# A layer boundary in a fused two-block network: the last weight halves of an output product run latent rows first, and its norm runs as two chains

**Profile.** One profiled execution on the slowest core, in us unless ns is written; L12 is line 12 of the kernel. 1 busy time (PEld: TensorE's weight loads), 2 busy tenths in 40 slices (PEclk: granted clock), 3 DMA queues, 4 the chain that ended last, 5 costly groups with the idle time before them and its releaser, 6 DMA issues.

```text
span 2146.7 us, 35432 instructions
## 1 busy us (share of the span) xinstructions
PE 2118.3 (99%) x14994; PEld 1933.1 (90%) x14994; DVE 1428.8 (67%) x2066; ACT 901.3 (42%) x1069; POOL 18.7 (1%) x36
## 2 busy tenths in 40 slices
PE   9999999999999999999999999999999999999998
PEld 8998999999989989999899768888788879999996
DVE  5556878675566557876865777887666456665665
ACT  4334465343344334474434352222444344443442
POOL 0000000000000000000000000000000000000000
PEclk9999999999999999999999999999999999999999
DMA  9555555576566554546566422222212232332331
GB/s 369 212 186 193 197 196 202 217 268 230 186 256 252 211 191 181 191 187 216 220 242 211 187 99 79 79 79 79 79 40 79 89 118 79 119 118 79 119 118 59
DMA packets 29021, 349.56 MB, mean 163 GB/s; under 512 B 3008, under 2 KB 5440, under 8 KB 8384
## 3 DMA queue, kind: packets, MB, share of 16 engines
q1 hardware_dynamic: 24688, 313.42, 39.7%
q0 software_dynamic: 4176, 33.89, 4.1%
HBM read 346.24 MB, written 1.05 MB: 162 GB/s over the span
## 4 chain that ended last, share of the span: by engine, by line
PE 92%; DVE 4%; ACT 2%; DVEq 1%; issue 1%; ACTq 0%; DMA 0%; SPq 0%
PE banks L794 13%; PE banks L789 12%; PE banks L790 12%; PE banks L942 12%; PE banks L1030 8%; PE banks L1105 6%; PE banks L1106 6%; PE banks L1109 6%; PE banks L1124 2%; PE banks L1120 2%; PE banks L1121 2%; PE banks L1302 2%; PE banks L1303 2%; PE banks L1301 2%; PE banks L806 2%; PE banks L898 1%
## 5 line engine op out<-in xcount | busy, mean ns | idle before, releaser
L2142 DVE TENSOR_TENSOR w_lo<-ring,w_hi 128x2048 fp32r<-128x2048 f32 x290 | 661.8, 2289 | 391.1 <-ACT w_hi L1551 385.1
L1551 ACT ACTIVATE w_hi<-ring 128x2048 fp32r<-128x2048 f32 x289 | 553.9, 1917 | 675.4 <-PE banks L794 449.9
L789 PE MATMUL banks<-x_hi,w_hi 128*128 128x256 f32 x2112 | 498.0, 278 | 0.5 <-ACT w_hi L1551 0.5
L790 PE MATMUL banks<-x_lo,w_hi 128*128 128x256 f32 x2112 | 496.9, 277 | 0.0
L789 PEld LDWEIGHTS banks<-x_hi,w_hi 128*128 128x128 f32 x2112 | 397.3, 188 | 1.5 <-issue 1.5
L790 PEld LDWEIGHTS banks<-x_lo,w_hi 128*128 128x128 f32 x2112 | 397.5, 188 | 0.0
L794 PE MATMUL banks<-x_hi,w_lo 128*128 128x256 f32 x2112 | 285.2, 278 | 0.9 <-DVE w_lo L2142 0.9
L794 PEld LDWEIGHTS banks<-x_hi,w_lo 128*128 128x128 f32 x2112 | 261.3, 188 | 1.3 <-DVE w_lo L2142 1.3
L1105 PE MATMUL banks<-x_hi,w_hi 128*128 128x512 f32 (+1 forms) x656 | 231.6, 366 | 0.0
L1106 PE MATMUL banks<-x_lo,w_hi 128*128 128x512 f32 (+1 forms) x656 | 224.8, 356 | 0.0
L1588 ACT ACTIVATE arena<-banks 128x512 f32<-128x512 f32 (+5 forms) x178 | 79.8, 471 | 283.1 <-PE banks L1109 164.0
(11 more groups left out here) (381 smaller groups left out, 2810.4 us busy)
## 6 DMA issues: line engine op xcount, KB each, us to landing
ring<-weights SPq DMA_DIRECT2D x147, 2048.0 KB, 7.8
arena<-mods POOLq DMA_DIRECT2D x11, 2048.0 KB, 11.4
bcast<-lnrows POOLq DMA_DIRECT2D x12, 512.0 KB, 5.2
ring<-weights SPq DMA_DIRECT2D x2, 1024.0 KB, 9.0
filt_sb<-filt POOLq DMA_DIRECT2D x2, 609.0 KB, 20.3
xrow<-x SPq DMA_DIRECT2D x2, 512.0 KB, 4.3
arena<-hy_consts POOLq DMA_DIRECT2D x1, 1024.0 KB, 11.6
xrow<-ctx_rows POOLq DMA_DIRECT2D x1, 1024.0 KB, 5.7
```

What stands on the lines that cost most here:

```text
L789: nc.tensor.matmul(out, hi[:, k, t * P:(t + 1) * P], x_h[:, k, :], start=k == 0, stop=False)
L790: nc.tensor.matmul(out, hi[:, k, t * P:(t + 1) * P], x_l[:, k, :], start=False, stop=False)
L1551: nc.scalar.activation(hi, raw, ACT.Copy).then_inc(w_hi_done, 1)
L2142: v.tensor_tensor(lo, raw, hi.bitcast(F32), ALU.subtract).then_inc(w_lo_done, 1)
```

**Timings so far.**

- time, median of 3 runs (lowest to highest): 2145.42 us (2143.98 to 2148.63)
- span of the profiled execution: 2146.7 us
- PE busy over the span: 2118.3 us (99%)
- DVE, ACT busy over the span: 1428.8 us (67%), 901.3 us (42%)
- 1742 to 1782 us: PE, DVE, ACT busy, of 40.00 us: 34.94, 27.42, 26.05 us
- granted PE clock from 1742 to 1782 us, and over 1782 to 1811 us: 0.91, 1.00
- PE busy from 1782 to 1811 us, of 29.00 us: 27.68 us

**Task.**

```python
def second_block(...):
    ...
    for layer in range(DEPTH):
        ...
        h_lat = rms_norm(x_lat, g_pre[layer]) * (1 + sc_l[:, None]) + sh_l[:, None]
        h_ctx = rms_norm(x_ctx, g_pre[layer]) * (1 + sc_c) + sh_c
        if layer % 2 == 0:
            y_lat, y_ctx = even_mixer(...)     # ends in: concat([hy*silu(g), att*silu(g)]) @ w_out   (2048 x 1024)
        else:
            y_lat, y_ctx = odd_mixer(...)      # begins in: h @ w_in -> q, k, v, o, z, gates
        x_lat = x_lat + ga_l[:, None] * rms_norm(y_lat, g_post[layer])
        if need_ctx:
            x_ctx = x_ctx + ga_c * rms_norm(y_ctx, g_post[layer])
    return x_lat

def rms_norm(x, g):
    y = xf * lax.rsqrt(jnp.mean(xf * xf, axis=-1, keepdims=True) + NORM_EPS)
    return y * g
```

**Patch.** The halves (3, 0) and (3, 1) of the output product now run as: half 0 with tiles 0 and 1, half 1 with tiles 0 and 1, half 0 with tiles 2 and 3, half 1 with tiles 2 and 3. `post` runs for the latent tiles ahead of `segment(0)`, and for the context tiles behind it. On ACT and DVE the weight half `qkv, 0, 0` is split behind the latent chain. On PE, `mod_columns(8)` moves behind the queries and the latent keys, and two value tiles instead of none stand ahead of `turn_segment(1)`; behind it, one fewer stands ahead of the gate columns and one fewer behind the transposed gates.

```diff
--- before.py
+++ after.py
@@ -1330,6 +1330,32 @@
                 out_half("even_y", "ey", j, side, lambda k, rows_: mixt_hi[:, k, rows_],
                          lambda k, rows_: mixt_lo[:, k, rows_], 4, lambda h, r: (h, r),
                          lambda k: pe.wait_ge(S2["mix_split"], k + 1))
+
+            def even_last():
+
+                halves = [HALF_OF[DEPTH, "ey", 3, side] for side in range(2)]
+                for tiles in ((0, 1), (2, 3)):
+                    for side, n in enumerate(halves):
+                        _, hi, lo = half_views(n)
+                        if tiles[0] == 0:
+                            hi_ready(n)
+                            lo_ready(n)
+                        for r in tiles:
+                            rows_, bank = slice(r * P, (r + 1) * P), plan["even_y"]["y", 1, r][0]
+                            for low in (False, True):
+                                for u in range(4):
+                                    k = KT + 4 * side + u
+                                    if low:
+                                        mm = nc.tensor.matmul(banks[:, bank, :], mixt_hi[:, k, rows_], lo[:, u, :],
+                                                              start=False, stop=k == 2 * KT - 1)
+                                        continue
+                                    for part_ in (mixt_hi, mixt_lo):
+                                        nc.tensor.matmul(banks[:, bank, :], part_[:, k, rows_], hi[:, u, :],
+                                                         start=False, stop=False)
+                            if side:
+                                mm.then_inc(full[bank], 1)
+                        if tiles[0] and side == 0:
+                            mm.then_inc(w_used, 1)
 
             for t in range(2):
                 b = take(pe, 0, "kv", "k", t)
@@ -1369,13 +1395,13 @@
                 turn_weights(h, (2,))
             even_half(0, 1)
             attend(Q_HEADS - 1)
-            for j in (1, 2, 3):
+            for j in (1, 2):
                 for side in range(2):
                     even_half(j, side)
+            even_last()
 
             mod_row(8, 0)
             turn_segment(0)
-            mod_columns(8)
             pe.wait_ge(S2["gw_split"], 1)
 
             def gate_columns(b, w):
@@ -1422,8 +1448,10 @@
             queries(0)
             keys_bank, first_keys = take(pe, 0, "ml", "k"), HALF_OF[DEPTH, "qkv", 0, 0]
             tile_t(banks[:, keys_bank, 0:SEQ], first_keys, 1, SEQ)
+            mod_columns(8)
+            for r in range(RT):
+                value_tile(0, r)
             turn_segment(1)
-            value_tile(0, 0)
             gate_columns(gates_bank, 1).then_inc(full[gates_bank], 1)
             tile_t(banks[:, keys_bank, SEQ:ROWS], first_keys, 1, SEQ, SEQ).then_inc(full[keys_bank], 1)
             pe.wait_ge(S2["gate_in"], 1)
@@ -1431,7 +1459,7 @@
             for j in range(4):
                 mm = nc.tensor.transpose(banks[:, b, j * P:(j + 1) * P], g_all[:, j * P:(j + 1) * P], ident)
             mm.then_inc(full[b], 1)
-            for r in range(1, 4):
+            for r in range(RT, 4):
                 value_tile(0, r)
             pe.wait_ge(S2["gate_log"], 1)
             b = take(pe, 0, "odd", "gq")
@@ -1884,8 +1912,8 @@
                     b = filled(act, 0, seg, "y", *key(h, r))
                     copy(q_j, banks[:, b, :], S2["post_ss"], ACT.Square, accum_out=rs[:, 16 + 2 * r + h:17 + 2 * r + h])
                     A.drain()
-                    if (seg, h, r) == ("even_y", 1, 1):
-                        dev_copy(rs[:, 12:14], rs[:, 24:26], 2)
+                    if (seg, h) == ("even_y", 1) and r % 2:
+                        dev_copy(rs[:, 12:14], rs[:, 24:26], (2, 4)[r // 2])
 
             for j in range(3):
                 for side in range(0 if j else 1, 2):
@@ -1894,7 +1922,6 @@
                     act.wait_ge(S2["gw_in"], 16)
                     copy(gw_hi[:], gw[:], S2["gw_hi"])
                     squares("even_y", 0, range(4), lambda h, r: (h, r))
-            after(DEPTH, "ey", 3, 0)
             copy(floor[:, 0:1], ones[:, 0:1], None, ACT.Sqrt)
 
             def row_squares(r):
@@ -1902,12 +1929,11 @@
                 copy(z[:, 1, :], xrow[:, r, :], S2["ssq_done"], ACT.Square, accum_out=rs[:, r:r + 1])
                 A.drain()
 
-            squares("even_y", 1, range(3), lambda h, r: (h, r))
+            squares("even_y", 1, range(RT), lambda h, r: (h, r))
             row_squares(0)
-            squares("even_y", 1, (3,), lambda h, r: (h, r))
             row_squares(1)
-            mod_copy(8)
-            dev_copy(rs[:, 12:16], rs[:, 24:28], 3)
+            after(DEPTH, "ey", 3, 0)
+            dev_copy(rs[:, 14:16], rs[:, 26:28], 3)
             act.wait_ge(S2["root_x"], 2)
             copy(yrow[:, 0, :], xrow[:, 0, :], S2["row_act"], scale=rs[:, 6:7])
             act.wait_ge(S2["gain_done"], 2)
@@ -1927,6 +1953,8 @@
                     copy(x2_his[1][:, 2 * q:2 * q + 2, cols_], xts[1][:, 2 * q:2 * q + 2, cols_], S2["x2_hi"])
 
             segment(0)
+            mod_copy(8)
+            squares("even_y", 1, range(RT, 2 * RT), lambda h, r: (h, r))
             for r in (2, 3):
                 row_squares(r)
             after(DEPTH, "ey", 3, 1)
@@ -2705,38 +2733,31 @@
                     dve.wait_ge(S2["post_ss"], 8 * layer + h * tiles + r + 1)
                     v.tensor_tensor(yrow[:, r, h * 512:(h + 1) * 512], banks[:, b, :],
                                     bcast[:, r // RT, h * 512:(h + 1) * 512], ALU.mult)
-
-            def post(seg, tiles, key, layer):
-
-
-                for p in range(tiles // 2):
-                    for r in (2 * p, 2 * p + 1):
-                        b = plan[seg]["y", *key(1, r)][0]
-                        dve.wait_ge(S2["post_ss"], 8 * layer + tiles + r + 1)
-                        v.tensor_tensor(yrow[:, r, 512:1024], banks[:, b, :], bcast[:, r // RT, 512:1024], ALU.mult)
-                    ss = rs[:, 16 + 4 * p:20 + 4 * p].rearrange("p (r h) -> p r h", h=2)
-                    mean, y = rs[:, 24:26], rs[:, 4:6]
-                    v.tensor_tensor(mean, ss[:, :, 0], ss[:, :, 1], ALU.add)
-                    v.drain()
-                    for r in (2 * p, 2 * p + 1):
-                        for h in range(2):
-                            dve.sem_inc(free[plan[seg]["y", *key(h, r)][0]], 1)
-                    v.tensor_scalar(mean, mean, 1.0 / D, 4 * NORM_EPS, ALU.mult, ALU.add)
-                    if p:
-                        dve.wait_ge(S2["ssq_done"], 6)
-                        v.tensor_scalar(rs[:, 26:28], rs[:, 0:2], 1.0 / D, NORM_EPS, ALU.mult, ALU.add)
-                        v.drain()
-                        root_of(rs[:, 4:8], rs[:, 24:28], rs[:, 12:16], rs[:, 8:12], 3)
-                        v.drain().then_inc(S2["root_x"], 1)
-                        v.tensor_scalar(yrow[:, 1, :], xrow[:, 1, :], rs[:, 7:8], None, ALU.mult)\
-                            .then_inc(S2["row_dve"], 1)
-                    else:
-                        v.drain()
-                        root_of(y, mean, rs[:, 12:14], rs[:, 14:16], 2)
-                    for j in range(2):
-                        r = 2 * p + j
-                        v.scalar_tensor_tensor(xrow[:, r, :], yrow[:, r, :], y[:, j:j + 1], xrow[:, r, :], ALU.mult,
-                                               ALU.add).then_inc(S2["post_done"], 1)
+                if layer == 0:
+                    v.drain()
+                    for r in range(tiles):
+                        dve.sem_inc(free[plan[seg]["y", *key(h, r)][0]], 1)
+
+            def post(p):
+
+
+                for r in (2 * p, 2 * p + 1):
+                    b = plan["even_y"]["y", 1, r][0]
+                    dve.wait_ge(S2["post_ss"], 4 + r + 1)
+                    v.tensor_tensor(yrow[:, r, 512:1024], banks[:, b, :], bcast[:, r // RT, 512:1024], ALU.mult)
+                ss = rs[:, 16 + 4 * p:20 + 4 * p].rearrange("p (r h) -> p r h", h=2)
+                mean, y = rs[:, 24:26], rs[:, 4:6]
+                v.tensor_tensor(mean, ss[:, :, 0], ss[:, :, 1], ALU.add)
+                v.drain()
+                for r in (2 * p, 2 * p + 1):
+                    dve.sem_inc(free[plan["even_y"]["y", 1, r][0]], 1)
+                v.tensor_scalar(mean, mean, 1.0 / D, 4 * NORM_EPS, ALU.mult, ALU.add)
+                v.drain()
+                root_of(y, mean, rs[:, 12:14], rs[:, 8:10], (2, 4)[p])
+                for j in range(2):
+                    r = 2 * p + j
+                    v.scalar_tensor_tensor(xrow[:, r, :], yrow[:, r, :], y[:, j:j + 1], xrow[:, r, :], ALU.mult,
+                                           ALU.add).then_inc(S2["post_done"], 1)
 
             for j in range(3):
                 for side in range(0 if j else 1, 2):
@@ -2745,8 +2766,14 @@
                     dve.wait_ge(S2["gw_hi"], 1)
```

(9 more changed lines are left out.)

**Effect.** The kernel needs nearly the same time, 0.43% more.

The changed kernel takes 2155.35 us (median of 20 runs, 2147.95 to 2162.2) where the kernel before takes 2145.34 us on the same chips (20 runs, 2138.91 to 2152.49). The ratio is 1.0043 with a 95% interval of 1.0032 to 1.0053: by it the change costs 9.2 us (6.9 to 11.4). The two medians lie 10.0 us apart, inside that interval.

The account below looks back on a forecast made before the run. PE was taken to bound the kernel. The gate transposes' delay of 4.6 us, passed on whole, and some 0.5 us for slow clock behind the new waits summed to a forecast of 2150.5 us, with a range of 2144.0 to 2155.0.

Parts of the forecast that it names:

- Latent features, queries and keys come about 5.5 us earlier: PE behind the modulation row: 16 latent transposes start at once, take 1.9 us; latent keys end near 1760.5, not 1766.2.
- The weight half's two parts: Value tiles' weight half, split behind the context norm: high part (ACT) at 1763.4, low part (DVE) at 1768.0, against 1765.8 before.
- PE waits some 3 and 2.7 us for them: At the two value tiles, PE waits some 3 us for the high part, 2.7 us for the low; tiles end near 1771.6.
- The gate columns wait again about 2 us: Behind the context transposes, with no filler, PE waits about 2 us for features that ACT makes from a full bank.
- Some 0.5 us for slow clock: Term added to the sum for slow clock behind PE's new waits: some 0.5 us.
- This delay of 4.6 us: Gate transposes reach DVE near 1781.6 instead of 1776.95, a delay of 4.6 us.
- The delay passes on whole: DVE is busy almost without a gap up to the first head, so all 4.6 us pass on; PE's fewer tile becomes idle.
- The way to a faster kernel: Faster context chain, both weight parts in time: gate transposes 1.6 us earlier, about 2143.8 us; faster by over 0.2%: chance 0.09.

**Why the prediction was right, and where its size was off.**

The forecast was slower, 2150.5 us with a range of 2144.0 to 2155.0, and 5.1 us above the kernel before. Measured were 9.2 us (6.9 to 11.4) more. The direction and the mechanism were right; the size was too small. The median of 2155.35 us lies 0.35 us above the range; the kernel before at 2145.42 us, from which the forecast was made, plus 9.2 us is 2154.6 us, just inside it. Times in the stage are counted in what follows from the start of the modulation row, the first work behind the output product.

**The main cause.** The change makes the latent rows early, and then sets two value tiles ahead of the context transposes. Their weight half is split behind the context norm, which the same change has moved behind the latent features. PE waits 2.49 us for its high part and 1.62 us for its low part, with slow products in between. The context rows are ready at 20.8 us, but their transposes begin at 26.6 us, and the gates come after that. With these two tiles multiplying a weight half that was ready, and no work altered, the loss fell from 9.2 us to 2.6 us (0.2 to 4.9).

**"Latent features, queries and keys come about 5.5 us earlier": right.** The latent keys end 5.84 us earlier. The wait of 3.40 us and the slow transposes (3.42 us, now 1.97 us) are gone.

**The weight half's two parts were placed at 17.9 and 22.5 us behind the modulation row: right.** They came at 17.6 and 22.7 us.

**"PE waits some 3 and 2.7 us for them": right in sum only with the clock counted.** The idle times were 2.49 and 1.62 us, 4.1 us and not 5.7. The 16 products between took 3.4 us, not the 1.9 us of the other tile, as the clock had fallen behind the first wait. These 1.5 us were hidden: without them PE would have waited longer for the low part. The tiles ended at 26.6 us, 0.5 us later than forecast.

**"The gate columns wait again about 2 us": right.** The waits were 1.17 and 0.88 us. In the kernel before, a value tile filled this time.

**"Some 0.5 us for slow clock": a term that was mis-sized.** In the kernel with only the tile order changed, the stretch from the context transposes to the gate transposes has the same order and the same two waits and was granted the full clock; it took 10.10 us. In the changed kernel it was granted 0.85 and took 11.53 us. So 1.4 us of slow clock passed on here, where 0.5 were forecast.

**"This delay of 4.6 us": too small without the clock too.** The gate transposes came 7.3 us late, against 5.1 us with the term for the clock. Beside the 0.9 us of clock that were missing, the tiles ended 0.5 us later than placed, and the stretch to the gates took 0.7 us more at the full clock than the forecast gave it. The forecast also set the end of the new context transposes (1773.4 us) beside the start of the old ones (1766.2 us); its sum goes from the end of the tiles and does not use that difference.

**"The delay passes on whole": right.** From the gate transposes to the first head's scores both traces take 23.9 us, as DVE's chain sets it. PE's one fewer value tile there turned into a wait of 2.72 us for the low part of a later weight half.

**The way to a faster kernel, that both weight parts come in time, did not occur.** Nor would it have been enough: with the waits for the weight half gone, the kernel was still 2.6 us above the kernel before.

**A link that the forecast left out.** DVE adds the modulation columns ahead of the root of the context rows, and the change sets PE's work on these columns behind the latent keys. DVE waited 0.90 us for them in the changed kernel, and 2.1 to 2.2 us in the three traces of its variants in which the clock was slow in the latent gate columns; in the kernel before it did not wait. In every trace with the split norm the context rows were ready 5.6 us behind the end of these columns. So part of the context rows' and the low part's lateness comes from the place of the modulation columns. A kernel with these columns moved forward again was not run.

**What the old tile order would have kept.** With the two tiles back in their old places and the norm still split, the kernel was 5.4 and 6.7 us slower than before in two sets of runs. PE then waits 5.65 us for the context rows and its transposes take 3.68 us. Filling that wait with further products brought the scores to 54.95 us, 0.2 us behind the kernel before. So the 5.84 us won on the latent side were kept by neither order: behind the latent features the context rows are ready at 20.8 us, 2.4 us later than the 18.4 us of before, while PE is free at 15 us, and the work that could fill the gap hangs on the same chain. Nor is the split norm needed for a loss: with only the two value tiles moved, on the kernel before, where their weight half was ready, the kernel was 6.7 us slower (2.8 to 10.5).

**What stays open.** The traces show 7.35 us, the timed runs 9.2 us; the first lies within the interval of the second. Three of the kernels tried were timed 2 to 4 us above what their traces show, and the one that reached the scores only 0.2 us late was timed 3.6 us (0.4 to 6.9) above. The profiled execution of the changed kernel was granted 0.997 of the clock, all of its other executions but one 0.993 to 0.996, so more slow clock in the usual execution is likely, but where it falls there was not seen. One trace of the kernel with the tiles put back shows a place: the clock was slow behind the scores too, and from there to the end it took 348.1 us, where all the other traces take 346.4 to 346.5.

**What to carry to other kernels.**

When one chain is split in two so that its first half ends sooner, ask what the bounding engine does next, and on which half each operand hangs: weights that are prepared by the engines of the chain are late with it, though their data were loaded long ago. Work moved ahead of a wait is taken from behind it, so count both places; here a tile was missing twice, behind the transposes and behind the gates. A gap on TensorE can cost more than its length. Add a term for the clock behind each new gap, and size it from a stretch of the same trace in which the clock was slow behind a gap. And where a small product of the bounding engine is moved, ask which chain waits for it: here the modulation columns, moved out of the latent rows' way, held up the context norm.

**What the runs showed of the hardware.**

The granted clock fell behind waits much shorter than the 5.65 us one: in the changed kernel from 0.4 us behind a wait of 2.49 us on, the products ran 0.21 us apart in place of 0.12, and so did those behind a wait of 0.88 us that followed one of 1.17 us. In the kernel with only the tile order changed the same two waits (1.17 and 0.89 us) were followed by products 0.12 us apart. Sixteen transposes took 3.68 and 3.67 us in two traces where the clock was granted at 0.50 behind 5.65 us of idling, which is the lower of its two levels (1.2 GHz), and 1.97 us at 1.00 (the upper, 2.4 GHz) when PE was kept at work.

The clock does not fall at the same place in every execution of one program. The kernel with the value tiles put back was traced twice: in one, the latent gate columns ran at the full clock and the scores began at 57.00 us; in the other those columns were slow (the low-part products took 1.91 us), the group of scores took 3.55 us in place of 1.99, and the scores began at 58.94 us. The Trainium skill, "TensorE: Matmul & The Clock Gate", section "What's actually happening", says that the number of slow matmuls of one and the same kernel varies from run to run; these two traces agree. So one trace prices a stage only to within some 2 us here. In the second trace a slow stretch on PE also reached the other engines: it delayed the modulation columns by 1.5 us, and the context rows with them.
